# First attention: rotations moved between the heads, two matvecs moved behind it, gate tiles spread to the last head, output weights ordered ahead

## The edit

The rotations of pairs 1 to 3 become steps between the heads, through one bank; the first heads wait for pair 0 alone. Their scratch moves to `tmpb`. The matvecs 4 and 5 leave the attention and run with 6 to 9 behind it, at other rates. The gate tiles are woven at 0.375 instead of 0.5 per step, on ScalarE and VectorE starting 0.4 later. The weights of `wo` and `wco` are loaded before the matvecs' weights, at other places in the ring. The two inverse roots of the latent norms become one operation, with the table loaded ahead.

```diff
     for j in range(6):
         add(f"gt{j // 2 + 1}" + "ab"[j % 2], ...)
-        if j < 2:
-            ada(4 + j, 5 + j)
...
+        if n == "wout0":
+            ada(4, 6)
+        if n == "wout1":
+            ada(6, 8)
         add(n + "a", src, (0, rows), (c, c + w))
-        ada(6 + i, 7 + i)
         add(n + "b", src, (0, rows), (c + w, c + 2 * w))
+    ada(8, 10)
...
-def weave(main, *others):
-    acc = [0.0] * len(others)
+def weave(main, *others, late=0.0):
+    acc = [-late] * len(others)
...
-        at = {"ada3a": RING, "ov6": LONG - 3072, "ada2_1_5b": 10240, "ov7": RING}.get(name, at)
+        at = {"ada3a": RING, "wob": 0, "ada4a": FIRST, "rt": RING + 1024, "ex0": 0, "ov6": LONG - 3072, "ada2_1_5b": 10240, "ov7": RING}.get(name, at)
...
             def extra():
                 gg = gates()
-                ad = chain(ada(4), ada(5))
                 for i in range(16):
-                    if 4 <= i < 8:
-                        next(ad, None)
-                        next(ad, None)
                     next(gg, None)
                     next(gg, None)
                     yield
-                each(ad)
...
-                    b = (5, 6, 0, 1)[hp]
+                    b = 7 if hp else 6
...
                     until(b, (turn_d, (1 + hp, 0)))
+                    yield
...
-            turn()
+            tn = turn()
+            next(tn)
             next(gx)
             next(gx)
-            weave(staggered([attention(h) for h in range(8)]), (gx, 0.5))
+            weave(staggered([attention(h) for h in range(8)]), (tn, 0.5), (gx, 0.375))
             each(gx)
             columns()
-            gln, gad = conv_norm(), chain(*[ada(j) for j in range(6, 10)])
-            weave(tiles4("wo", 0, oT1, [(at_o, 7)]), (gln, 1), (gad, 0.6))
+            gln, gad = conv_norm(), chain(*[ada(j) for j in range(4, 10)])
+            weave(tiles4("wo", 0, oT1, [(at_o, 7)]), (gln, 1), (gad, 0.5))
             each(gln)
-            weave(tiles4("wco", 8, cacc, [(cn_a, ("s", 3))]), (gad, 0.6))
-            weave(w_out(), (gad, 1))
+            weave(tiles4("wco", 8, cacc, [(cn_a, ("s", 3))]), (gad, 1))
+            weave(w_out(), (gad, 1.6))
...
# VectorE, in attention(h)
-                    e.wait_ge(turn_d, (4, 2))
+                    e.wait_ge(turn_d, (1, 2))
...
-            weave(staggered([attention(h) for h in range(8)]), (gx_, 0.5), (taps_, 0.4))
+            weave(staggered([attention(h) for h in range(8)]), (tn, 0.5), (gx_, 0.375), (taps_, 0.4), late=0.4)
...
-            weave(gated(0), (gln, 1), (gad, 0.6))
+            weave(gated(0), (gln, 1), (gad, 0.5))
             each(gln)
-            weave(gated(8), (gad, 0.6))
-            weave(w_out(), (gad, 1))
+            weave(gated(8), (gad, 1))
+            weave(w_out(), (gad, 1.6))
```

More of the change, by code:

```diff
@@ L92, in chunks @@
         add(f"gt{j // 2 + 1}" + "ab"[j % 2], "w_in", (0, D), (2208 + 256 * j, 2464 + 256 * j))
-        if j < 2:
-            ada(4 + j, 5 + j)
-    for i, (n, src, rows) in enumerate((("wo", "w_o_attn", 512), ("wco", "w_conv_out", 512), ("wout0", "w_out", D),
-                                        ("wout1", "w_out", D))):
-        w, c = 2048 * 128 // rows, 512 * (n == "wout1")
+    for n, src, rows, c in (("wo", "w_o_attn", 512, 0), ("wco", "w_conv_out", 512, 0), ("wout0", "w_out", D, 0), ("wout1", "w_out", D, 512)):
+        w = 2048 * 128 // rows
+        if n == "wout0":
+            ada(4, 6)
+        if n == "wout1":
+            ada(6, 8)
         add(n + "a", src, (0, rows), (c, c + w))
-        ada(6 + i, 7 + i)
         add(n + "b", src, (0, rows), (c + w, c + 2 * w))
+    ada(8, 10)
     add("rt", "router", (0, D), (0, 36))
@@ L233 @@
 WIDE = ORDER[ORDER.index("woa"):ORDER.index("gqk0a")]
-EARLY = ("ada3a", "ada1a", "ada1b")
+EARLY = ("ada3a", "ada1a", "ada1b", "rt")
 SPLIT = [n for n in ORDER if PLACE[n][1] == 2048 and n[:3] != "ada" and n[0] not in "uw"]
@@ L392, in build_program @@
         apt = [eflat[:, 512 * i:512 * i + 512].rearrange("p (k t) -> p k t", k=2) for i in range(2)]
-        sc3 = as_[0]
+        sc3 = halves(tmpb[:, :])
         cosT = small[64:96, 258:514]
@@ L497, in build_program @@
         latsq_a, latsq_p = sig("latsq_a", range(5)), sig("latsq_p", range(2))
-        latrt_a = sig("latrt_a", range(4))
+        latrt_a = sig("latrt_a", range(3))
         latn_d = sig("latn_d", range(5))
@@ L817, in latnorm @@
                     i.then_inc(latsq_p.up(s))
-                    until(1 + s, (latrt_a, 2 * s))
+                    until(1 + s, (latrt_a, s))
             def gates():
@@ L1600, in latnorm @@
                     e.wait_ge(latsq_p, s)
-                    fn(rstd[:, s, :], banks[1 + s][:, 0:256], ACT.Ln, 1.0 / n, epsc).then_inc(latrt_a.up(2 * s))
-                    e.wait_ge(latrt_a, 2 * s)
-                    fn(rstd[:, s, :], rstd[:, s, :], ACT.Exp, -0.5).then_inc(latrt_a.up(2 * s + 1))
+                    fn(rstd[:, s, :], banks[1 + s][:, 0:256], ACT.Ln, 1.0 / n, epsc).then_inc(latrt_a.up(s))
+                e.wait_ge(latrt_a, 1)
+                fn(rstd[:, :, :], rstd[:, :, :], ACT.Exp, -0.5).then_inc(latrt_a.up(2))
             def gates():
@@ L2047, in scalar_program @@
             each(beside(split, "in0", in0))
+            act.preload_act_table_set("natural_log")
             e.wait_ge(lat_d, 4)
@@ L2057, in scalar_program @@
             next(gx)
-            weave(staggered([attention(h) for h in range(8)]), (gx, 0.5))
+            weave(staggered([attention(h) for h in range(8)]), (gx, 0.375), late=0.4)
             each(gx)
@@ L2287, in latnorm @@
                     g = vcol("q_norm_g", k) if k < 3 else vcol("kv_norm_g", k - 3)
-                    e.wait_ge(latrt_a, 1 if k < 3 else 3)
+                    e.wait_ge(latrt_a, 2)
                     stt(v, v, g, rstd[:, 0 if k < 3 else 1, :], ALU.mult, ALU.mult).then_inc(latn_d.up(k))
@@ L2309, in extra @@
                     yield
-                each(ad)
             def turn():
                 for i in range(5):
-                    p = banks[(2, 5, 6, 0, 1)[i]]
+                    p = banks[(2, 6, 7, 7, 7)[i]]
                     e.wait_ge(turn_p, i)
@@ L2327, in turn @@
                     tt(v, v, s, ALU.add).then_inc(turn_d.up((i, 2)))
+                    if i:
+                        yield
             def attention(h):
@@ L3156, in gpsimd_program @@
             next(gx_)
-            weave(staggered([fox_head(h) for h in range(8)]), (gx_, 0.5))
+            weave(staggered([fox_head(h) for h in range(8)]), (gx_, 0.375))
             each(gx_)
```

## The program it belongs to

```python
def first_block(x, c, positions, ada_w, ada_b, ...):
    ada = c_act @ ada_w[l] + ada_b[l]                  # a matvec, 1024 x 6144
    sh1, sc1, gt1, sh2, sc2, gt2 = [... for a in jnp.split(ada, 6, axis=-1)]
    h = rmsnorm(x, norm1_g[l]) * (1.0 + sc1) + sh1
    z = h @ w_in[l]
    q_lat, kv_lat, k_rope, conv_in, gate_logits = jnp.split(z, SPLIT_POINTS, axis=-1)
    q = (rmsnorm(q_lat, q_norm_g[l]) @ w_uq[l]).reshape(B, S, N_HEADS, QK_DIM)
    q_nope, q_pe = jnp.split(q, [QK_NOPE_DIM], axis=-1)
    q_pe = apply_rope(q_pe, ...)                       # rotation, 8 heads
    kv = (rmsnorm(kv_lat, ...) @ w_ukv[l])...
    attn = causal_block_attention(qh, kh, v, positions)
    y_attn = attn @ w_o_attn[l]
    u = causal_depthwise_conv(glu_a * sigmoid(glu_b), conv_w[l], conv_b[l])   # 31 taps
    u = silu(layernorm(u, conv_ln_g[l], conv_ln_b[l]))
    y_conv = u @ w_conv_out[l]
    g_attn, g_conv = jnp.split(sigmoid(gate_logits), 2, axis=-1)
    y = (g_attn * y_attn + g_conv * y_conv) @ w_out[l]
    x = x + gt1 * y
    h = rmsnorm(x, norm2_g[l]) * (1.0 + sc2) + sh2
    x = x + gt2 * hierarchical_moe(h, ...)
```

## Where the time went without the edit

| | |
|---|---|
| time, median of 3 runs | 1213.63 us (1212.24 to 1217.85) |
| the profiled execution's own time | 1212.93 us |
| its span | 1211.1 us |
| granted TensorE clock, mean | 0.937 |
| 210 to 220 us: TensorE busy, granted clock | 6.52 us, 0.76 |
| one multiply-add of a matvec on VectorE, mean | 809 ns |
| busy: TensorE, VectorE, ScalarE, GpSimd | 90%, 52%, 41%, 33% |

### Its profile

How to read it: one execution, slowest core, us unless ns; L and a number is a source line. 1 busy time by engine, 2 the same in 40 slices (tenths; PEclk the granted TensorE clock), 3 DMA queues, 4 the chain that set the end, 5 groups by cost and what they waited for, 6 DMA issues and landing times. The chain is left out here.

```text
span 1211.1 us, 20112 instructions
## 1 busy us (share of the span) xinstructions
PE 1088.7 (90%) x8142; PEld 929.3 (77%) x8142; DVE 628.2 (52%) x1366; ACT 493.5 (41%) x1103; POOL 401.4 (33%) x337
## 2 busy tenths in 40 slices
PE   5899778998999999998799989999889978999986
PEld 1796577788767777776788889899779868788866
DVE  4689965364433455555464435544453434455553
ACT  1635333502211011014386656736744534565532
POOL 0551433020000000113376465455443426455421
PEclk9799889898899999998799989999989988899987
DMA  9524340776099999614023212222211213333301
GB/s 366 199 92 178 108 170 13 301 303 241 22 378 359 402 391 396 254 70 178 35 105 107 71 70 82 95 81 97 78 63 56 86 40 138 105 109 135 106 35 35
DMA packets 25867, 186.22 MB, mean 154 GB/s; under 512 B 4144, under 2 KB 4912, under 8 KB 5680
## 3 DMA queue, kind: packets, MB, share of 16 engines
q1 hardware_dynamic: 24192, 184.77, 40.0%
q10 hardware_dynamic: 432, 0.18, 0.1%
q0 software_dynamic: 1152, 0.00, 0.0%
HBM read 196.46 MB, written 1.05 MB: 163 GB/s over the span
## 5 line engine op out<-in xcount | busy, mean ns | idle before, releaser
L2983 POOL TENSOR_TENSOR wL<-ring,wH 128x512 fp32r<-128x512 f32 x210 | 282.8, 1360 | 317.0 <-ACT wH L1535 316.5
L683 PE MATMUL bank<-xH,wH 128*128 128x256 f32 x800 | 253.4, 317 | 16.2 <-DVE xL L2144 12.3
L683 PE MATMUL bank<-xH,wL 128*128 128x256 f32 x800 | 234.8, 293 | 0.0
L683 PE MATMUL bank<-xL,wH 128*128 128x256 f32 x800 | 234.2, 293 | 0.0
L683 PEld LDWEIGHTS bank<-xH,wH 128*128 128x128 f32 x800 | 161.8, 202 | 31.1 <-issue 23.1
L683 PEld LDWEIGHTS bank<-xH,wL 128*128 128x128 f32 x800 | 162.3, 203 | 4.6 <-issue 4.3
L683 PEld LDWEIGHTS bank<-xL,wH 128*128 128x128 f32 x800 | 161.8, 202 | 0.0
L1535 ACT ACTIVATE wH<-ring 128x512 fp32r<-128x512 f32 x264 | 154.7, 619 | 17.3 <-DMA ring<-in_wts 9.7
L683 PE MATMUL bank<-ring,xg 128*128 128x256 f32 x640 | 145.6, 381 | 2.4 <-DMA ring<-in_exw 2.4
L683 PEld LDWEIGHTS bank<-ring,xg 128*128 128x128 f32 x640 | 119.5, 190 | 25.0 <-DMA ring<-in_exw 5.5
L2144 DVE SCALAR_TENSOR_TENSOR sz<-ring,cact,sz 128x512 f32<-128x512 f32 x154 | 124.6, 809 | 11.7 <-DMA ring<-in_wts 7.7
(11 more groups left out here) (205 smaller groups left out, 1893.5 us busy)
## 6 DMA issues: line engine op xcount, KB each, us to landing
ring<-in_wts SPq DMA_DIRECT2D x123, 1024.0 KB, 5.0
ring<-in_exw SPq DMA_DIRECT2D x32, 1536.0 KB, 9.2
ring<-in_wts SPq DMA_DIRECT2D x1, 1152.0 KB, 5.0
xT<-in_xT SPq DMA_DIRECT2D x1, 1024.0 KB, 11.6
out<-hT SPq DMA_DIRECT2D x4, 256.0 KB, 2.6
cst<-in_cst SPq DMA_DIRECT2D x1, 800.0 KB, 15.7
ring<-in_wts SPq DMA_DIRECT2D x1, 640.0 KB, 3.6
vec<-in_vec SPq DMA_DIRECT2D x1, 217.0 KB, 5.8
```

Source lines behind the costliest of these rows:

```text
L683: return pe.matmul(o, l, r, start=start, stop=stop, skip_group_check=True)
L2983: return pool.tensor_tensor(o, x, h.bitcast(F32), ALU.subtract)
```

## On the chip

The kernel now needs 0.71% less time.

The changed kernel took 1204.96 us, median of 4 runs (1202.6 to 1205.65), against 1214.45 us for the kernel before in the same runs. The ratio is 0.9929 (95% interval 0.9903 to 0.9956), so it is faster by 0.7%. The forecast was 1198 us in a range of 1187 to 1209. The profiled execution took 1205.49 us with a span of 1203.3 us, 7.8 us less than the 1211.1 us before.

A forecast was written before the change was run, and what follows sets the result against it. The prediction took each head's chain between TensorE, VectorE and ScalarE to set the pace in the first attention. About 20 us saved there less 4 us for late gated products gave net 16 us: 1198 us, range 1187 to 1209.

The forecast's parts named there:

- 20 us from the heads: First attention, about 123 to 220 us: three delays of the heads removed, about 20 us in sum, all on the path.
- 12 from the matvecs: First attention: two matvecs between maximum and normalisation in VectorE's order delay three heads by 4.2 us; moving them saves some 12.
- 4 from starting on the first rotated pair: Start of the heads: first maximum waits for all four rotated pairs; starting on pair 0 alone saves about 4 us.
- 4 from spreading the gate tiles: Last heads: gates run out one to two heads early; spreading them saves perhaps 4 us, part through the clock.
- In the first stretch no engine is full: First attention, about 123 to 220 us: each head's chain between TensorE, VectorE and ScalarE sets the pace, not a full engine.
- The clock behind the heads: Last heads: part of the perhaps 4 us from spreading gates was to come through the clock; no separate size given.
- charged 4 us behind the heads: Output projections: two moved matvecs add 13 us of VectorE work, nearly full at 240 to 250; late gated products cost 4 us.
- The earlier output weights remove no wait: Output projections: loading their weights earlier should remove no wait, as TensorE showed none on them.
- The counter-case that it named: Behind the heads: matvecs await late loads before the convolution's norm; projections stall by the heads' gain, about 1214 us.

## Review

### Why the prediction was right on the heads and too high on the gain

The kernel became faster by 0.7% (1214.45 to 1204.96 us), where 16 us had been forecast. The main cause of the gain is that the two matvecs left VectorE's order between a head's maximum and its normalisation. The main cause of its being little more than half of that is that the weights of a later matvec, number 6, then came late, because they had moved behind other weights in the order of the loads. They held the last gated product on VectorE (a tile of `wco`'s result times its gate), on which `w_out` waited 6.6 us. With these weights alone loaded earlier the kernel took 1198.33 us.

**The heads: right in mechanism and size.** The forecast was 20 us from the heads: 12 from the matvecs, 4 from starting on the first rotated pair, 4 from spreading the gate tiles. Measured from the projection to q up to `wco`, the stretch became 20.3 us shorter. The parts were measured one by one. With the two matvecs alone put back between the heads, `wo` started at 216.4 instead of 205.2 us and the kernel took 1211.36 us, so they are worth 11 us to the heads, beside the moved rotations. With the rotations alone put back ahead of the heads, the heads took 3.0 us more (1207.92 us in all). With the gate tiles at the earlier rate, `wco` started 3.2 us later (1207.48 us in all). Each part is a little under its forecast, and together they make some 17 of the 20.3 us. The rest is in none of them alone and was not isolated, so that the total met the forecast so closely is in part luck.

**"In the first stretch no engine is full": misread.** For the stretch of the heads the forecast gave TensorE's 4.15 busy us of 10 for it, at 140 to 150 us. In the same window VectorE was busy 9.79 of 10 us. The matvecs took time there from an engine that had none to spare, which fits their 11 us.

**The clock behind the heads: right, and the larger part.** Part of the last 4 us, for spreading the gate tiles, was put down to the clock. It was 2.3 of the 3.2 us. With gates that run out early the granted clock was 0.52 at 200 to 210 us, near the lower of its two levels (1.2 of 2.4 GHz), and the first 24 matmuls of `wo` took 7.68 us; with spread gates it was 1.00 and they took 5.34 us. The Trainium skill, "TensorE: Matmul & The Clock Gate", Part 1, says that the throttled clock is the default and activity releases it; the trace agrees, since TensorE had been waiting on the bare last heads just before (busy 2.33 of 5 us from 195 to 200 us).

**What was given back: the step that failed.** The forecast charged 4 us behind the heads, for gated products made late because VectorE is nearly full there. It put nothing into the sum for late loads. The stretch from `wco` to the end of `w_out` became 10.5 us longer. With the same work in the same order, and only the weights of matvec 6 loaded ahead of the first `w_out` weights, the wait ahead of `w_out` fell from 6.6 to 1.2 us, the end of `w_out` came 7.3 us earlier, and the kernel took 1198.33 us. The stretch was then 3.5 us longer than before. So 4 us were about right for the moved work, though late products were only 1.2 us of it, and the late loads, 7 us, were the term that was missing. VectorE waited 2.3 and 4.4 us for the two halves of matvec 6, with the last gated product behind.

What held the loads was their order. They use eight semaphores in turn, so a load waits for its place in the ring and also until the chunk eight ahead of it has been used up. The change put the two halves of matvec 6 eight behind the two halves of `wco`. They were issued at 230.97 and 238.77 us, each when TensorE had used up that half, though the place of the first was free from 222.9 us. Loaded earlier in the order, they were issued at 213.78 and 222.41 us, though other loads into that part of the ring went out from 205.1 us: again when the chunks eight ahead, the two halves of `wo`, had been used up. Neither more semaphores nor an order on VectorE with matvec 6 behind the last gated product was tried.

The DMA itself had room. It was busy only 0.32 and 0.35 of the time in the two windows from 220 to 240 us, and 0.97 in the next, once the loads had been issued. The Trainium skill, "DMA: Bandwidth & Descriptors", Anatomy of one DMA, says that a DMA engine does not wait on semaphores and that the wait lies with the sequencer that issues. The trace agrees: from 205 to 250 us the issuing queue waited 36.1 us for TensorE, which was still using the earlier chunks.

Two smaller terms make up most of the rest of the 10.5 us. The granted clock was 0.74 in the window of the wait and 0.92 in the next, after TensorE had stood still, and `w_out` took 1.6 us longer from its restart to its last addition than with the weights in time (31.6 for 30.0 us). And the moved matvecs bring two more column steps of TensorE (8 small matmuls behind each matvec) into a stretch where it was full; behind each step, the next matmul starts 0.81 us later. With 6.6, 1.6 and 1.6 us that is 9.8 of 10.5.

**"The earlier output weights remove no wait": true, but half the question.** The forecast looked at whether loading the projections' weights early would help, and not at whose weights would go late for it. The counter-case that it named, matvecs that wait for late loads in VectorE's order, is what happened, only ahead of the last gated product instead of the convolution's norm. VectorE did wait 4.5 us for a matvec's weights ahead of the norm as well, but TensorE had `wo` to do meanwhile and showed no wait for it.

**A term that was missing.** The projection to q started 1.9 us later than before. In both profiles TensorE waited 2.7 us ahead of the latents' sums of squares; those then took 4.08 us in the changed kernel, in a window with a granted clock of 0.83, and 2.40 us before, at 1.00. The same sums took 3.84 to 4.08 us in three of the variants of the changed kernel. Why the clock fell there and not before was not isolated. The one operation for the two inverse roots comes right behind these sums. In both profiles TensorE went from a gate tile straight into the projection to q, so nothing waited for the roots, and no gain from joining them shows.

### What to carry to other kernels

When loads are put in a new order, ask for every chunk that moves back what must have been used up before it may be issued: what lies in its place, and, where a few semaphores are used in turn, the chunk that had its semaphore. Free DMA time and a free place do not help a load that is held by the other of the two. In an engine with a fixed order, look at what stands behind a wait, not at how long it is: with the weights of matvec 6 in time VectorE still waited 13.0 us in all for loads between 200 and 290 us (17.6 us with them late), and nearly none of it cost TensorE anything. Work that is moved off a latency chain takes its loads and its small partners on other engines along, and the place where it lands has to be looked at for those as well.

### What the runs showed of the hardware

Operations of the rotations with both inputs in SBUF took up to two and a half times as long beside GpSimd. In the kernel with all rotations ahead of the heads, VectorE's timeline has the same operations without and with GpSimd at work, and GpSimd's row follows:

```profile
131.37 0.67 DVE L2139 TENSOR_TENSOR arena<-arena,small 32x512 f32<-32x512 f32 x1
132.08 0.68 DVE L2139 TENSOR_TENSOR arena<-arena,tmpb 32x512 f32<-32x512 f32 x1
133.22 0.69 DVE L2139 TENSOR_TENSOR tmpb<-bank,small 32x512 f32<-32x512 f32 x1 [0.46 <-PE bank L684]
133.84 1.33 DVE L2139 TENSOR_TENSOR arena<-arena,small 32x512 f32<-32x512 f32 x1
135.20 1.67 DVE L2139 TENSOR_TENSOR arena<-arena,tmpb 32x512 f32<-32x512 f32 x1
```

```profile
133.33 3.00 POOL L2978 TENSOR_TENSOR wL<-ring,wH 128x512 fp32r<-128x512 f32 x2 [22.36 <-ACT wH L1532]
```

With both inputs in SBUF the operation takes 0.67 or 0.68 us alone and 1.33 and 1.67 us while GpSimd splits weights; with one input in PSUM (`bank`) its 0.69 us at 133.22 to 133.91 overlap the same GpSimd row without harm. The Trainium skill, "SBUF — State Buffer", SBUF: two separate sides, says that VectorE with two SBUF inputs and GpSimd take one shared port pair in turns, each for a whole instruction. The trace agrees on which operations slow down, 1.33 and 1.67 us against 0.69; whether each turn lasts a whole instruction cannot be read from these rows.
